# The 1/rms row formed by matrix products, the eighth V block taken apart, and attention's filler projections moved between transposes and attention product

### What is the reference?

```python
h = rms_norm(x, ln_mix_g)
q, k, v, u, gate_logits = split(h @ w_in)            # q, k: 8 heads x 2 maps x 64; v: 8 x 128
s = q @ k.T / 8 + bias;  p = softmax(where(visible, s, -1e30))     # for both maps of a head
o = rms_norm((p[0] - lam * p[1]) @ v, subln_g, 1e-5) * (1 - lambda_init)
y_attn = o @ w_proj_attn
z = [causal_window_mean(u_g, w) - u_g for w in (2, 4, 8, 16)]      # four groups of 256 channels
y_pool = (z @ w_pool_grp * pool_scale) @ w_proj_pool
g_attn, g_pool = split(sigmoid(gate_logits))
x = x + (g_attn * y_attn + g_pool * y_pool) @ w_out
x = x + relu(rms_norm(x, ln_mlp_g) @ w_mlp_up) ** 2 @ w_mlp_down
return rms_norm(x, ln_final_g)
```

### Which lines change?

The scratch tensor and its four transfers go. On VectorE `rstd.n` now also multiplies the identity matrix with the columns of `std`, which gives diagonal blocks (`diag`). A new step `R.n` on TensorE multiplies a matrix of ones with them, which puts 1/rms on all partitions in a PSUM bank, and a new step `row.n` on VectorE copies it to `scale_bc`. There are three such pieces (blocks 0 and 1, 2 to 5, 6 and 7).

For a bank to be free, `VX.k` covers seven blocks only, and the eighth, `V.0.7` (`VX_LAST`), is a product of its own afterwards, in the bank of `V.0.0`. The four weight units of VX, with their raw and high slots, are therefore held until `V.0.7` has read them. The tables of when `x` and the first units are loaded and split are written anew; units 4 and 5 are now split behind `rstd.1`. In attention both K halves stand between S and PT, and most fillers between PT and AV. The sigmoid of the two gates is taken in two steps. Five more filler projections than before come behind `S.7`. GpSimd's last loads now also wait for `lin.ga.3`.

```diff
 START = """
-    h.0 h.1 h.2 h.3 h.4 norm.0 norm.1 rstd.0 h.5 h.6 h.7 norm.2 norm.3 norm.4 win norm.5 d.0 norm.6 norm.7 rstd.1 d.1 d.2 d.3
-    VX.0 VX.1 VX.2 VX.3 VX.4 VX.5 VX.6 VX.7 V.0.0 V.0.1 V.0.2 V.0.3 V.0.4 V.0.5 V.0.6 V.0.7 lin.u.0 bias lin.u.1 lin.u.2 lin.u.3
+    h.0 VX.0 h.1 h.2 VX.1 h.3 h.4 VX.2 norm.0 norm.1 rstd.0 R.0 h.5 VX.3 h.6 VX.4 h.7 row.0 win VX.5 norm.2 norm.3 d.0 norm.4
+    VX.6 norm.5 d.1 norm.6 norm.7 rstd.1 d.2 VX.7 R.1 V.0.0 V.0.1 V.0.2 V.0.3 V.0.4 V.0.5 V.0.6 row.1 d.3 V.0.7 R.2 lin.u.0 row.2
...
-    S.0 exp.0.1 exp.0.0 tp.map.0 K.1.0 diff.0 tp.map.1 K.1.1 PT.0 lin.q.2 AV.0 lin.q.3
-    S.1 exp.1.1 K.2.0 exp.1.0 tp.q.1 lin.gp.0 diff.1 K.2.1 PT.1 lin.gp.1 AV.1 V.2.0
...
-    S.6 exp.6.1 K.7.0 lin.ga.2 exp.6.0 lin.ga.3 diff.6 K.7.1 PT.6 gates lin.pp.0 AV.6 o_norm.0.4 lin.pp.1
-    S.7 exp.7.1 lin.pp.2 exp.7.0 tp.o.0 lin.pp.3 diff.7 PT.7 o_norm.4.7 pre.lin.pa.0 AV.7 pre.lin.pa.1
+    S.0 exp.0.1 exp.0.0 tp.map.0 K.1.0 diff.0 tp.map.1 K.1.1 PT.0 lin.q.2 lin.q.3 AV.0
+    S.1 exp.1.1 exp.1.0 tp.q.1 K.2.0 diff.1 K.2.1 PT.1 lin.gp.0 lin.gp.1 AV.1
...
+    S.6 exp.6.1 exp.6.0 K.7.0 gates.gp lin.ga.0 diff.6 K.7.1 PT.6 V.3.4 V.3.5 V.3.6 V.3.7 AV.6 o_norm.0.4
+    S.7 exp.7.1 exp.7.0 lin.ga.1 lin.ga.2 diff.7 lin.ga.3 PT.7 lin.pp.0 gates.ga tp.o.0 lin.pp.1 o_norm.4.7 AV.7 lin.pp.2
...
-CHUNK_AHEAD = (0, 1, 1, 2, 2, 3, 3, 4)
-PACK_AHEAD = 3
-X_AHEAD = (2, 2, 4, 4, 5, 5, 6, 6)
+CHUNK_AHEAD = (0, 1, 1, 2, 2, 3, 3, 3)
+PACK_AHEAD = 1
+X_AHEAD = (1, 1, 4, 4, 4, 4, 4, 4)
-EARLY = steps("h.0 h.1 h.3 h.5 h.6 h.7")
+EARLY = steps("h.0 h.2 h.4 h.6 rstd.1 rstd.1")
...
-            for n, (a, b) in enumerate(X_PARTS):
-                pool.wait_ge(x_inv, n + 1)
-                pool.dma_start(std_rows[a:b].rearrange("t p -> p t"), std[:, a:b], allow_slow_non_contiguous=True).then_inc(std_stored, 16)
-                pool.wait_ge(std_stored, 16 * n + 16)
-                pool.dma_start(scale_bc[:, a * P:b * P], std_rows[a:b].rearrange("(o t) p -> o (t p)", o=1).to_broadcast([P, (b - a) * P]))\
-                    .then_inc(scale_in, 16)
...
+                elif kind == "R":
+                    n = item[1]
+                    pe.wait_ge(diag_ready, 1 if n == 0 else 2)
...
+                    a, b = ROWS[n]
+                    pe.matmul(row_ps(n), ones[:, :], diag[:, a:b], start=True, stop=True).then_inc(row_full, 1)
```

More of the change, by code:

```diff
@@ L108 @@
+    S.3 exp.3.1 exp.3.0 K.4.0 diff.3 K.4.1 PT.3 V.2.3 V.2.4 V.2.5 AV.3
+    S.4 exp.4.1 exp.4.0 K.5.0 diff.4 K.5.1 PT.4 V.2.6 V.2.7 V.3.0 V.3.1 AV.4
+    S.5 exp.5.1 exp.5.0 K.6.0 diff.5 K.6.1 PT.5 lin.gp.2 lin.gp.3 V.3.2 AV.5 V.3.3
+    S.6 exp.6.1 exp.6.0 K.7.0 gates.gp lin.ga.0 diff.6 K.7.1 PT.6 V.3.4 V.3.5 V.3.6 V.3.7 AV.6 o_norm.0.4
+    S.7 exp.7.1 exp.7.0 lin.ga.1 lin.ga.2 diff.7 lin.ga.3 PT.7 lin.pp.0 gates.ga tp.o.0 lin.pp.1 o_norm.4.7 AV.7 lin.pp.2
 """
 MERGE = """
-    o_norm.7.8 pre.lin.pa.2 tp.o.1 pre.lin.pa.3 lin.pa.0 lin.pa.1 lin.pa.2 tp.m.0 lin.pa.3 pre.lin.out.0 tp.m.1
+    o_norm.7.8 lin.pp.3 tp.o.1 pre.lin.pa.0 pre.lin.pa.1 pre.lin.pa.2 pre.lin.pa.3 lin.pa.0 lin.pa.1 lin.pa.2 tp.m.0 lin.pa.3 pre.lin.out.0 tp.m.1
@@ L155, in units_for @@
         return UNITS[("VX", item[1] // 2 * 2)]
+    if item == VX_LAST:
+        return [u for k in range(0, KC, 2) for u in UNITS[("VX", k)]]
     if item[0] in ("V", "K"):
@@ L228, in number @@
         elif kind == "VX":
-            new, ends = 1 - item[1] % 2, item[1] % 2 == 1
+            new, ends = 1 - item[1] % 2, False
         elif item[:2] == ("V", 0):
-            new, ends = 0, False
+            new, ends = 0, item == VX_LAST
         elif kind == "V":
@@ L248, in number @@
             last = last and not ahead
-            if item == ("VX", KC - 1):
-                DONE[u] = ("lin_full", TB)
-            elif kind in ("down", "VX") or not last:
+            if kind == "down" or not last:
                 mids += 1
@@ L425, in build @@
         z_tok = map_tok = gate_a
+        diag = gate_a.rearrange("p (t n) -> p t n", t=TB)
+        ones = o_part
         d_t = [[pool_t[:, 0], pool_t[:, 1]], [pt_hi_t[:, :, :], pt_lo_t[:, :, :]]] + \
@@ L588, in _ @@
                 for k in range(KC):
+                    if k == 2 and u == PACK_AHEAD:
+                        sp.dma_start(pack[:, :], consts).then_inc(pack_in, 16)
                     if CHUNK_AHEAD[k] == u:
@@ L603, in _ @@
         def _(pool):
+            pool.memset(ones[:, :], 1.0).then_inc(ones_set, 1)
             pool.dma_start(table, rel_bias_table).then_inc(table_in, 16)
@@ L754, in _ @@
                 elif kind == "gates":
[L755 to L757 removed]
+                    w = item[1]
+                    gate = {"gp": gate_p, "ga": gate_a}[w]
+                    wait_freed(act, ("lin", w, NG - 1))
+                    act.activation(gate[:, :], gate[:, :], ACT.Sigmoid, scale=std[:, 0:1]).then_inc(gate_on, 1)
                 elif kind == "out":
@@ L1028, in _ @@
                     wait_unit(units[0])
-                    for t in range(TB):
+                    for t in range(TB - 1):
                         for x, w in PASSES:
@@ L1032, in _ @@
                                             start=(k, x, w) == (0, 0, 1), stop=(k, x) == (KC - 1, 1))
-                        if k == KC - 1 and t < TB - 1:
+                        if k == KC - 1:
                             ins.then_inc(lin_full, 1)
[L1035 to L1038, removed]
+                elif item == VX_LAST:
+                    wait_bank(item)
+                    for k in range(KC):
+                        for x, w in PASSES:
+                            ins = pe.matmul(lin_bank(item), h_t[x][:, k, cols(TB - 1, P)], unit(units[k // 2], w)[:, cols(k % 2, HALF)],
+                                            start=(k, x, w) == (0, 0, 1), stop=(k, x) == (KC - 1, 1))
+                        if k % 2 and k < KC - 1:
+                            ins.then_inc(unit_done, 1)
+                    ins.then_inc(lin_full, 1)
+                elif kind == "R":
+                    n = item[1]
+                    pe.wait_ge(diag_ready, 1 if n == 0 else 2)
+                    if n == 0:
+                        pe.wait_ge(ones_set, 1)
+                    elif n == 1:
+                        pe.wait_ge(row_copied, 1)
+                    else:
+                        wait_freed(pe, ("V", 0, 2))
+                    a, b = ROWS[n]
+                    pe.matmul(row_ps(n), ones[:, :], diag[:, a:b], start=True, stop=True).then_inc(row_full, 1)
                 elif kind == "V" and item[1] == 0:
```

44 lines of the change are left out of this document (26 added, 18 removed).

### What does the profiler show before the change?

One profiled execution on the slowest core, in us unless ns is written; L12 is line 12 of the kernel. 1 busy time (PEld: TensorE's weight loads), 2 busy tenths in 40 slices (PEclk: granted clock), 3 DMA queues, 4 the chain that ended last, 5 costly groups with the idle time before them and its releaser, 6 DMA issues.

```text
span 507.3 us, 6213 instructions; the slowest of 8 cores (502.2 to 507.3 us)
## 1 busy us (share of the span) xinstructions
PE 415.3 (82%) x2410; PEld 361.7 (71%) x2410; DVE 319.3 (63%) x389; ACT 249.4 (49%) x352; POOL 95.8 (19%) x70
## 2 busy tenths in 40 slices
PE   0999500997799999999999999992777896999985
PEld 0888400986578888888889888882777675877863
DVE  2431578874656654444654346766586789999992
ACT  3441436662544623324423345666544595777831
POOL 1000000021101010010100100101110478269740
PEclk9999955898899999999999999997798998999997
DMA  7998930778424521201412114699979986799301
GB/s 227 329 183 141 258 102 1 193 233 202 124 60 157 137 83 49 84 11 61 152 48 84 24 68 155 202 303 321 377 261 288 284 286 221 249 329 338 120 0 41
DMA packets 25932, 86.06 MB, mean 170 GB/s; under 512 B 4880, under 2 KB 4880, under 8 KB 25904
## 3 DMA queue, kind: packets, MB, share of 16 engines
q1 hardware_dynamic: 22608, 81.57, 51.5%
q0 software_dynamic: 3152, 4.10, 3.9%
q10 hardware_dynamic: 144, 0.00, 0.0%
HBM read 85.02 MB, written 0.58 MB: 169 GB/s over the span
## 4 chain that ended last, share of the span: by engine, by line
PE 49%; DVE 24%; DMA 10%; ACT 7%; SPq 5%; issue 4%; POOL 1%; ACTq 0%; DVEq 0%; POOLq 0%
PE lin_ps L1088 18%; DMA w_raw<-in_weights 10%; PE lin_ps L1114 9%; PE lin_ps L1077 7%; DVE w_lo L793 6%; PE s_ps L1192 5%; ACT w_hi L670 4%; PE s_ps L1136 2%; DVE w_lo_map L793 2%; PE s_ps L1163 2%; DVE w_lo_gates L793 2%; SPq L581 2%; PE lin_ps L1176 1%; SPq L585 1%; PE tp_ps L1002 1%
## 5 line engine op out<-in xcount | busy, mean ns | idle before, releaser
L793 DVE TENSOR_TENSOR w_lo<-w_raw,w_hi 128x1024 fp32r<-128x1024 f32 x71 | 90.2, 1280 | 65.9 <-ACT w_hi L670 65.6
L670 ACT ACTIVATE w_hi<-w_raw 128x1024 fp32r<-128x1024 f32 x78 | 81.5, 1054 | 46.8 <-DMA w_raw<-in_weights 33.1
L1088 PE MATMUL lin_ps<-h_lo,w_hi 128*128 128x512 f32 x128 | 51.2, 400 | 0.0
L1088 PE MATMUL lin_ps<-h_hi,w_hi 128*128 128x512 f32 x128 | 50.1, 391 | 0.0
L1088 PE MATMUL lin_ps<-h_hi,w_lo 128*128 128x512 f32 x128 | 50.0, 390 | 0.0
L714 ACT ACTIVATE k_hi<-k_raw 128x512 fp32r<-128x512 f32 x16 | 10.1, 632 | 65.5 <-DVE k_raw L862 65.5
L1077 PE MATMUL lin_ps<-w_lo,h_hi 128*128 128x256 f32 x128 | 36.8, 287 | 0.0
L1077 PE MATMUL lin_ps<-w_hi,h_hi 128*128 128x256 f32 x128 | 36.2, 283 | 0.0
L1077 PE MATMUL lin_ps<-w_hi,h_lo 128*128 128x256 f32 x128 | 36.2, 283 | 0.0
L862 DVE TENSOR_TENSOR k_raw<-lin_ps,scale_bc 128x512 f32<-128x512 f32 x16 | 11.1, 692 | 32.6 <-PE lin_ps L1088 32.6
L1114 PE MATMUL lin_ps<-w_lo,h_hi 128*128 128x256 f32 x96 | 28.3, 295 | 2.8 <-DVE gate_a L902 2.8
(11 more groups left out here) (308 smaller groups left out, 1158.2 us busy)
## 6 DMA issues: line engine op xcount, KB each, us to landing
w_raw<-in_weights SPq DMA_DIRECT2D x92, 512.0 KB, 6.9
w_raw_map<-in_weights SPq DMA_DIRECT2D x12, 512.0 KB, 9.3
x_raw<-in_x_t SPq DMA_DIRECT2D x8, 512.0 KB, 11.1
x_tok<-in_x SPq DMA_DIRECT2D x8, 512.0 KB, 28.9
w_raw_end<-in_weights SPq DMA_DIRECT2D x8, 512.0 KB, 7.6
w_raw_own<-in_weights SPq DMA_DIRECT2D x8, 512.0 KB, 8.4
scale_bc<-in_weights SPq DMA_DIRECT2D x3, 512.0 KB, 9.5
probs<-in_weights SPq DMA_DIRECT2D x3, 512.0 KB, 10.0
```

The lines of the kernel that those rows point to most:

```text
L670: act.activation(unit(u, 0), raw_unit(u), ACT.Copy).then_inc(w_hi_ready, 1)
L793: dve.tensor_tensor(unit(u, 1), raw_unit(u), f32(unit(u, 0)), ALU.subtract).then_inc(w_lo_ready, 1)
L1088: ins = pe.matmul(lin_bank(item), unit(units[0], w)[:, cols(k, P)], h_t[x][:, k, cols(half, HALF)], start=(k, w, x) == (0, 0, 1), stop=(k, ...
```

### How long did it take before?

| | |
|---|---|
| median of 3 runs | 510.89 us (510.05 to 511.24) |
| the profiled execution | 509.1 us |
| span of its slowest core, core 3 | 507.3 us (all cores: 502.2 to 507.3) |
| TensorE busy | 415.3 us, 82% of the span |
| VectorE busy | 319.3 us, 63% |
| ScalarE busy | 249.4 us, 49% |
| GpSimd busy | 95.8 us, 19% |
| transfers | 86.06 MB, mean 170 GB/s |

### What was predicted before the run?

The start was taken as bound by loads of units not yet needed, then 30 us of VectorE in line. Terms -23.2 - 5.4 - 3.1 - 2.5 = -34.2 us from 509.1 gave 474.9, forecast 477; 8-in-10 range 467 to 491.

### What happened to the run time?

Run time went down by 7.1%.

The changed kernel takes 475.1 us (median of 4 runs, 473.2 to 476.6), the kernel before 511.1 us beside it: ratio 0.9291, 95% interval 0.9244 to 0.9338. The profiled execution took 476.2 us, with a span of 474.2 us on core 6. The forecast was 477. (In some executions one die ran at a lower granted clock; the ratios leave those out, for `with_pairs` none could be formed, and of `start_only` a core of the other die is read.)

The account below looks back on a forecast made before the run.

Parts of the forecast that it names:

- Transfers: Start: the fall from 348 to 148 and 19 GB/s comes with the std_rows write and goes without it.
- The rival that the stretch would stay: Start: slow transfers remain, V.0.0 out at 67.1 instead of 59.8, 7.3 us of gain lost, 484 us; chance 0.2.
- What held the start: Start: ScalarE's splits of units 4 and 5, waiting for loads, held the window sums until 58.0 us.
- Times of the start: Start, step by step: V.0.0 out 59.8, V.0.7 done 65.3 to 67, K.0.0 at 80.4 instead of 103.6; gain 23.2 us.
- From there VectorE paces: After V.0.7, up to K.0.0: VectorE's moves and splits set the pace, with unit 12's low part at 79 us.
- Attention: Heads: seven 1.2 us waits ahead of AV go, -8.4; S waits +2.0, head 6's softmax +1.0; net -5.4 us.
- The forecast's own terms for S: S behind AV: waits of 0.2 us in five heads and 0.6 us behind heads 0 and 1, together +2.0.
- Head 7: After S.7: difference at about +17 us, 6.5 of the 9.6 us wait stay, -3.1 us.
- the 5 to 8 us ahead of PT.7: Head 7, a sign to show in the profile: TensorE waits 5 to 8 us ahead of PT.7.
- `o_tok`: After AV.7: o_tok ready 5.8 us later, two fillers of 5.7 us cover it, -2.5 of the 3.0 us wait.
- The end: After S.7: moved fillers cost neither gain nor loss, last load issue 426 to 434 us, nothing counted for loads.
- the rival of 0.15: Late stages: moved fillers are not free, a unit is issued every 1.84 us, time 496 us; chance 0.15.

Follow-up runs that it names:

- with_pairs: Changed kernel with the unread write of std_rows put back as 128 pieces of 8 bytes; no ratio, profiled execution 475.7 us.
- start_only: Changed kernel's new start with the attention and merge lists of the kernel before; 0.956 of the kernel before.
- with_write: Changed kernel with the first write of std_rows (256 elements, read by nobody) put back on GpSimd's queue; 480.4 us, 0.9386 of the kernel before.
- before_splits_late: Kernel before, with the splits of weight units 4 and 5 behind rstd.1 on ScalarE; 1.004 of the kernel before.
- v_first: Changed kernel with d.2 behind V.0.0 and V.0.1 on ScalarE and VectorE; 0.9286 of the kernel before.
- both_orders: Changed kernel with diff.7 ahead of four splits, d.2 behind V.0.1 and d.3 behind V.0.7; 472.1 us, 0.9292 of the kernel before.
- gates_later: Changed kernel with the attention gate's sigmoid behind o_norm.7.8 and lin.pp.3 on ScalarE; 0.9283 of the kernel before.

### Why the prediction came out as it did

- **Transfers.** Right, and shown by `with_write`: no fall of GB/s without the write. The rival that the stretch would stay, 0.2, is out; its price of 7.3 us was too high by 2 to 3 (0.9386 against 0.9302 of before is 4.3 us, against the 0.9291 of the result 4.9).
- **What held the start.** Here a step failed. The prediction put the late window sums down to ScalarE's splits ("what held them is on ScalarE"). `before_splits_late` moved these splits and gained nothing, since the row itself was only back at 54 us. The splits were one of two bounds; the earlier trace rows had the other, a read of the row issued at 47.3, which landed 9.3 us later, 1.4 us ahead of the window sums; I used it for the transfers only. That the forecast survived is luck in this step: the change removes both.
- **Times of the start.** Window sums 34.3 (forecast 33.6 to 34), ScalarE's root of `rstd.1` 50.4 (50.3), V.0.0 out 60.0 (59.8), K.0.0 80.4 as a median (80.4) and 81.7 on core 6, S.0 109.0 as a median (109). V.0.7 was mis-sized: it took 8.6 us and ended at 68.6, not 65.3 to 67. Behind 6.4 us of waiting the granted clock was 0.50, the lower of its two levels (1.2 GHz), from 60 to 66 us, and 0.98 from 66 to 70. (The slow first products of VX, which the prediction calls half clock, have the same pace of 0.43 us each, but the granted clock reads 1.00 there, so that their cause was the clock is not shown.) The longer V.0.7 cost nothing at K.0.0, because VectorE's work had the same length: `v_first` gave TensorE 5 us and got 0.6 at S.0, `both_orders` also took away the wait behind d.3 and got 1 to 3. "From there VectorE paces" is borne out by the two.
- **Attention.** S.0 to S.7 took 201.6 us before and 181.3 after, 14.4 of it the five moved fillers: -5.9 against -5.4. The waits of S were 1.0 behind heads 0 and 1 (0.6 forecast), none behind heads 2 to 5 and 0.4 behind head 6 (0.2 each); the wait for head 6's softmax was 0.7 (1.0). The forecast's own terms for S, 0.2 five times and 0.6 twice, make 2.2 and not the 2.0 of the sum; the waits came to 2.4.
- **Head 7.** 9.9 us of waiting became 5.3 on core 6 (0.4 + 1.9 + 3.05), -4.6 against -3.1, and five of the eight cores have 1.6 instead of 3.05. The difference came 16.3 us behind S.7 (17 forecast); but a wait of 1.9 us for the bank of `lin.ga.1`, whose move-out stands behind both exponentials and a split on ScalarE, was not in the working, and part of the 9.6 us went there. So the 5 to 8 us ahead of PT.7, named as a sign, did not show. Which of the two lengths the wait has follows from the clock. Windows behind the wait for the bank and behind the wait ahead of PT.7, of core 6 and of core 0:

```profile
302.00:305.00 3.00, 2.91 (x24) 2.70 (x23) 3.00 (x4) 3.00 (x5) 0.00 (x0) 1.00 0.90 328
308.00:311.00 3.00, 3.00 (x17) 3.00 (x18) 3.00 (x4) 2.09 (x3) 0.00 (x0) 0.58 0.94 276
...
297.00:300.00 3.00, 3.00 (x16) 3.00 (x16) 3.00 (x4) 3.00 (x5) 0.00 (x0) 0.50 0.75 243
303.00:306.00 3.00, 3.00 (x26) 3.00 (x27) 3.00 (x4) 2.03 (x3) 0.36 (x1) 1.00 0.72 264
```

  PT.7 starts 16.3 us behind S.7 on both, as VectorE sets it. On core 0 the granted clock falls to 0.50 behind the first wait, TensorE needs longer for `lin.ga.3`, and that only shortens the wait for PT.7. On core 6 it falls behind the second wait, and TensorE is 1.5 us later from there on. All sixteen cores in the two profiles of the changed kernel show one or the other: nine the early fall with the short wait, seven the late fall with the long one. Why it falls early on some and late on others no run here shows. It makes half of the 3 us between core 0's 179.6 and core 6's 182.6 from S.7 to the end; the rest arises between 65 and 75 us behind S.7.
- **`o_tok`.** This term is wrong: -2.5 forecast, +0.1 found. I kept the 5.8 us from AV.7 to `o_tok`; it became 9. ScalarE's timeline shows why:

```profile
314.57 1.28 ACT L761 ACT_TABLE_LOAD   x1
...
319.41 1.28 ACT L756 ACT_TABLE_LOAD   x1
320.70 0.30 ACT L756 ACTIVATE o_std<-o_ssq,eps_col 128x3 f32<-128x3 f32 x1
320.91 0.35 ACT L747 ACTIVATE o_part<-s_ps,coef 128x128 f32<-128x128 f32 x1
```

  The second load, for the root, stood there before as well. The sigmoid between PT.7 and AV.7 adds the first, its own 1.2 us, and pushes the root's load and two splits back, so `o_part` comes 2.4 us behind AV.7's end (318.5) and not at once. `gates_later` puts this at 1.6 of the 3.2 us; that the rest is VectorE's order was not tested.
- **The end.** S.7 to the end 182.6 us on core 6 (182.3 by the forecast's terms, 173.5 + 14.4 - 3.1 - 2.5), last issue 434 (426 to 434). That sum holds by errors that cancel, which is luck: the 2.5 us of `o_tok` are missing, while head 7 gave 1.5 more than forecast, and the wait for `h_t`, which I had left alone, fell from 2.5 to 0.3. The loads ran at 330 GB/s with a DMA share of 0.99 from 340 to 420 us, and on core 6 TensorE has no wait for them beyond 0.4 us; the rival of 0.15 (1.84 us a unit, 496 us) is out.

### What carries over to other kernels?

A late step can have two causes of the same length: follow every input of it back to its release, since the wait shown names only the last one, and taking that away alone may gain nothing. Read the granted clock behind a wait of TensorE too: a lower clock ahead of a further wait costs nothing, and behind the last one it is paid. When a step that changes ScalarE's table moves next to a chain that TensorE waits for, count its loads and what queues behind them. Where two engines are equally full, moving work between steps moves the wait; what gained here at the end was taking a short result ahead of four splits, though part of the wait came back later.

### What did the hardware show that I had not expected?

A write of 1 KB in 256 pieces of 4 bytes, 20.8 us from issue to landing, took the loads of 0.5 MB from 338 GB/s to 126, 107 and 67 for 15 us, though the DMA share stood at 0.62 to 1.40: the engines were busy and moved little. On another core they stayed slow after its own write had landed. The same kilobyte in 128 pieces of 8 bytes landed in 6.9 us and left 284 GB/s or more.

The same instructions took 179.6 us from S.7 to the end on some cores and 182.6 on others. Half of the 3 us is one fall of the granted clock to 0.50, which came ahead of a wait on the former and behind it on the latter.
